# Storing the expert biases once per part instead of by column halves in an MoE encoder layer

## The diff under test

`bias_rows`, `bias_raw`, `bias_sel`, `item_row` and `row_number` go from 128 to 64 partitions. `b1` is loaded whole twice (partitions 0 to 31 for the high part, 32 to 63 for the low part) instead of in four pieces by column halves. ScalarE's rounding covers 64 partitions of 2048 elements instead of 128 of 1024, VectorE's subtraction one piece of 32 x 2048 instead of two of 32 x 1024, and the row numbers are written in two pieces instead of four. The four bias matmuls all use rows 0 to 63, where they used rows 0 to 63 and 64 to 127 in turn.

```diff
-        row_number = at("row_number", [P, 1], F32, c1 + 896)
+        row_number = at("row_number", [2 * NE, 1], F32, c1 + 896)
...
-        bias_raw = at("bias_raw", [P, 2, 512], F32, r1 + 57344)
-        bias_rows = at("bias_rows", [P, 2, 512], F32R, r1 + 81920)
+        bias_raw = at("bias_raw", [2 * NE, 2 * FF], F32, r1 + 57344)
+        bias_rows = at("bias_rows", [2 * NE, 2 * FF], F32R, r1 + 81920)
...
-        item_row = at("item_row", [P, GC], F32, r3 + 4096)
-        bias_sel = at("bias_sel", [P, P], F32R, r3 + 4352)
+        item_row = at("item_row", [2 * NE, GC], F32, r3 + 4096)
+        bias_sel = at("bias_sel", [2 * NE, P], F32R, r3 + 4352)
...
-            b1_halves = b1[0].rearrange("e (n h c) -> e h n c", h=2, c=512)
-            for q in range(4):
-                sp.dma_start(bias_raw[q * NE:(q + 1) * NE, :, :], b1_halves[:, q // 2]).then_inc(bias_in, 16)
+            for h in range(2):
+                sp.dma_start(bias_raw[h * NE:(h + 1) * NE, :], b1[0]).then_inc(bias_in, 16)
...
-            act.wait_ge(bias_in, 64)
-            act.activation(bias_rows[:, :, :], bias_raw[:, :, :], ACT.Copy).then_inc(bias_split_hi, 1)
+            act.wait_ge(bias_in, 32)
+            act.activation(bias_rows[:, :], bias_raw[:, :], ACT.Copy).then_inc(bias_split_hi, 1)
...
-                for q in range(4):
-                    quarter = slice(q * NE, (q + 1) * NE)
-                    step(dve.tensor_scalar(item_row[quarter, NE:NE + OVER],
-                                           ps[quarter, 5 * 512 + 256:5 * 512 + 256 + OVER], float(q * NE), None, ALU.add))
+                step(dve.tensor_copy(item_row[0:NE, NE:NE + OVER], ps[0:NE, 5 * 512 + 256:5 * 512 + 256 + OVER]))
+                step(dve.tensor_scalar(item_row[low, NE:NE + OVER], ps[low, 5 * 512 + 256:5 * 512 + 256 + OVER], float(NE),
+                                       None, ALU.add))
...
-                dve.tensor_tensor(bias_sel[:, :], row_number[:, :].to_broadcast([P, P]), row.to_broadcast([P, P]),
+                dve.tensor_tensor(bias_sel[:, :], row_number[:, :].to_broadcast([2 * NE, P]), row.to_broadcast([2 * NE, P]),
                                   ALU.is_equal).then_inc(bias_sel_ready, 1)
...
+            low = slice(NE, 2 * NE)
             dve.wait_ge(bias_split_hi, 1)
-            for q in (1, 3):
-                low = slice(q * NE, (q + 1) * NE)
-                dve.tensor_tensor(bias_rows[low, :, :], bias_raw[low, :, :], bias_rows[low, :, :].bitcast(F32), ALU.subtract
-                                  ).then_inc(bias_split_lo, 1)
-            for q in range(4):
-                quarter = slice(q * NE, (q + 1) * NE)
-                last = dve.tensor_scalar(item_row[quarter, :], slot_iota[quarter, 0:GC], float(q * NE), None, ALU.add)
-            step(last)
+            dve.tensor_tensor(bias_rows[low, :], bias_raw[low, :], bias_rows[low, :].bitcast(F32), ALU.subtract
+                              ).then_inc(bias_split_lo, 1)
+            step(dve.tensor_copy(item_row[0:NE, :], slot_iota[0:NE, 0:GC]))
+            step(dve.tensor_scalar(item_row[low, :], slot_iota[low, 0:GC], float(NE), None, ALU.add))
...
                 for n in range(4):
-                    rows_h = slice((n % 2) * 2 * NE, (n % 2 + 1) * 2 * NE)
-                    last = pe.matmul(bank(n), bias_sel[rows_h, :], bias_rows[rows_h, n // 2, :], start=True, stop=False)
+                    last = pe.matmul(bank(n), bias_sel[:, :], bias_rows[:, n * 512:(n + 1) * 512], start=True, stop=False)
```

More of the change, by code:

```diff
@@ L678, in hi_part @@
                 elif q == 9:
-                    act.wait_ge(bias_split_lo, 2)
+                    act.wait_ge(bias_split_lo, 1)
                 act.activation(w_hi[slot(i, c) % HR][:, :], ring[slot(i, c)][:, :], ACT.Copy).then_inc(hi_done, 1)
@@ L1450, in first_product @@
                 if isinstance(i, int) and i == 0:
-                    pe.wait_ge(bias_split_lo, 2)
+                    pe.wait_ge(bias_split_lo, 1)
                 else:
@@ L1502, in list_items @@
                 pe.matmul(ps[0:1, 4 * 512 + 256:4 * 512 + 256 + OVER], e_iota[:, :], item_in[:, :], start=True, stop=True)
-                pe.matmul(ps[:, 5 * 512 + 256:5 * 512 + 256 + OVER], e_iota[:, :].to_broadcast([NE, P]),
+                pe.matmul(ps[0:2 * NE, 5 * 512 + 256:5 * 512 + 256 + OVER], e_iota[:, :].to_broadcast([NE, 2 * NE]),
                           item_in[:, :], start=True, stop=True).then_inc(over_done, 1)
```

## The program it belongs to

```python
logits = (hf @ w_router) + b_router
top_v, top_i = lax.top_k(logits, TOP_K)          # 4 of 32
...
def expert_block(args):
    xg, e = args
    a = xg @ w1[e] + b1[e]                       # (rows, 1024) @ (1024, 2048) + (2048,)
    glu, lin = a[:, :D_FF], a[:, D_FF:]
    glu = jnp.minimum(glu, SWIGLU_LIMIT)
    lin = jnp.clip(lin, -SWIGLU_LIMIT, SWIGLU_LIMIT)
    act = glu * jax.nn.sigmoid(SWIGLU_ALPHA * glu) * (lin + 1)
    return act @ w2[e] + b2[e]
```

## The kernel as it stood

| | |
|---|---|
| time, median of 3 runs | 1564.84 us (1562.41 to 1565.79) |
| profiled execution, its own time / span | 1565.79 us / 1564.0 us |
| granted TensorE clock, mean | 0.969 |
| busy: TensorE matmul / VectorE / ScalarE / GpSimd | 95% / 81% / 63% / 19% |
| chain that ended last, share of TensorE | 74%, of it 68% on L1442 and 1% on L1456 |
| matmuls on L1456 | 128, four for each of 32 items |
| split of a weight chunk: VectorE (L1117) / ScalarE (L680), mean | 2278 ns / 1910 ns |
| DMA from HBM over the span | 287 GB/s |

### Profiler output for the unedited kernel

One profiled execution on the slowest core, in us unless ns is written; L12 is line 12 of the kernel. 1 busy time (PEld: TensorE's weight loads), 2 busy tenths in 40 slices (PEclk: granted clock), 3 DMA queues, 4 the chain that ended last, 5 costly groups with the idle time before them and its releaser, 6 DMA issues.

```text
span 1564.0 us, 21636 instructions
## 1 busy us (share of the span) xinstructions
PE 1479.4 (95%) x7265; PEld 1199.3 (77%) x7265; DVE 1262.5 (81%) x1270; ACT 990.5 (63%) x798; POOL 303.6 (19%) x197
## 2 busy tenths in 40 slices
PE   5998888977899999999999999999999999999996
PEld 4886667865578888888888888888888888888885
DVE  5546776347689998899999999998999999999984
ACT  3343455124267777777777777777777777777763
POOL 1111032000022222222222222222222222222221
PEclk9999899977899999999999999999999999999998
DMA  5302000544399999999999999999999999999981
GB/s 192 108 1 108 1 1 0 202 192 169 117 378 371 376 370 383 376 357 368 382 381 373 364 370 371 370 384 375 364 372 376 371 380 370 367 362 381 370 322 28
DMA packets 88863, 449.74 MB, mean 288 GB/s; under 512 B 8994, under 2 KB 10018, under 8 KB 56068
## 3 DMA queue, kind: packets, MB, share of 16 engines
q1 hardware_dynamic: 80868, 421.32, 70.0%
q0 software_dynamic: 7392, 25.96, 7.2%
q10 hardware_dynamic: 576, 2.10, 0.3%
HBM read 432.57 MB, written 16.78 MB: 287 GB/s over the span
## 4 chain that ended last, share of the span: by engine, by line
PE 74%; DVE 2%; issue 1%; DMA 0%; ACT 0%; POOL 0%; DVEq 0%; POOLq 0%; ACTq 0%
PE ps L1442 68%; PE ps L1456 1%; PE ps L1424 1%; PE ps L1430 1%; PE ps L1417 1%; DVE w_lo L1117 1%; PE ps L1476 0%; DMA x_tok<-hf_rows,g_idx 0%; DVE lin L1137 0%; DVE bias_rows L1194 0%; DVE x_lo L1122 0%; DVE act_lo L1127 0%; POOL out L511 0%; DVE act_tok L1142 0%; DVE acc L1171 0%
## 5 line engine op out<-in xcount | busy, mean ns | idle before, releaser
L1117 DVE TENSOR_TENSOR w_lo<-w,w_hi 128x2048 fp32r<-128x2048 f32 x384 | 860.4, 2278 | 0.1
L680 ACT ACTIVATE w_hi<-w 128x2048 fp32r<-128x2048 f32 x384 | 713.7, 1910 | 102.1 <-PE ps L1442 102.1
L1442 PE MATMUL ps<-w_hi,x_hi 128*128 128x512 f32 x1024 | 291.0, 406 | 0.5 <-DVE w_lo L1117 0.5
L1442 PE MATMUL ps<-w_lo,x_hi 128*128 128x512 f32 x1024 | 277.2, 393 | 0.0
L1442 PE MATMUL ps<-w_hi,x_lo 128*128 128x512 f32 x1024 | 276.6, 392 | 0.0
L510 POOL TENSOR_TENSOR tick<-half_pow 128x1 f32<-128x1 f32 x32 | 160.6, 5019 | 446.4 <-ACT y_tok L716 446.4
L1442 PEld LDWEIGHTS ps<-w_lo,x_hi 128*128 128x128 f32 x1024 | 194.0, 189 | 42.3
L1442 PEld LDWEIGHTS ps<-w_hi,x_lo 128*128 128x128 f32 x1024 | 193.7, 189 | 41.8
L1442 PEld LDWEIGHTS ps<-w_hi,x_hi 128*128 128x128 f32 x1024 | 183.9, 190 | 47.3 <-issue 14.5
L1442 PE MATMUL ps<-w_hi,act_hi 128*128 128x512 f32 x512 | 160.8, 395 | 4.9 <-DVE act_lo L1127 4.9
L1442 PE MATMUL ps<-w_hi,act_lo 128*128 128x512 f32 x512 | 160.3, 394 | 0.0
(11 more groups left out here) (234 smaller groups left out, 1555.0 us busy)
## 6 DMA issues: line engine op xcount, KB each, us to landing
w<-in_w SPq DMA_DIRECT2D x384, 1024.0 KB, 7.7
raw<-in_w_in SPq DMA_DIRECT2D x8, 1024.0 KB, 6.9
raw<-in_w_out SPq DMA_DIRECT2D x1, 4096.0 KB, 12.6
acc<-in_x SPq DMA_DIRECT2D x4, 512.0 KB, 5.5
hf_rows<-hf ACTq DMA_DIRECT2D x4, 512.0 KB, 5.8
out<-acc SPq DMA_DIRECT2D x4, 512.0 KB, 2.8
raw<-in_w_in SPq DMA_DIRECT2D x2, 512.0 KB, 8.3
x_tok<-hf_rows,g_idx POOLq DMA_INDIRECT x34, 8.0
```

Of the source, the lines that this page charges most:

```text
L680: act.activation(w_hi[slot(i, c) % HR][:, :], ring[slot(i, c)][:, :], ACT.Copy).then_inc(hi_done, 1)
L1117: dve.tensor_tensor(w_lo_at[slot(i, c)][:, :], at_c[:, :], w_hi[slot(i, c) % HR][:, :].bitcast(F32), ALU.subtract).then_inc(lo_done, 1)
L1442: last = pe.matmul(bank(b), lhs[:, k, :], rhs[:, cols], start=(begin and j == 0 and m == 0), stop=(end and j == len(pieces) - 1 and m == 2))
```

## A guess before measuring

The prediction took TensorE alone to bound the expert loop: 1564.8 us, plus 9.0 for the bias matmuls over 32 experts, minus 0.8 given back at the start and in the list stage, makes 1573.0 us; range 1567 to 1582.

## Timing with the edit

Run time went up by 0.90%.

| | before | after |
|---|---|---|
| time, median of 10 runs each | 1566.70 us (1562.41 to 1574.20) | 1581.46 us (1577.14 to 1583.76) |
| ratio, 95% interval | | 1.0090 (1.0074 to 1.0107) |
| profiled execution, its own time / span | 1565.79 / 1564.0 us | 1585.09 / 1583.3 us |
| granted TensorE clock, mean | 0.969 | 0.965 |
| busy: TensorE matmul / VectorE | 1479.4 / 1262.5 us | 1501.6 / 1261.1 us |

A forecast was written before the change was run, and what follows sets the result against it.

The forecast's parts named there:

- That TensorE alone sets the pace of the loop: Expert loop: the chain of waits is TensorE alone, so anything added to TensorE is paid once per expert, 32 times.
- That two of the four ran together before: Bias matmuls before the change: on two row halves in turn, two start at 530.76 and two near 531.11, 0.66 us together.
- the price of four in a row: Bias matmuls on rows 0 to 63, one after another: 4 x 0.231 = 0.92 us, adding 0.26 us per expert.
- the term in the sum: Loss taken for the four bias matmuls: 0.28 us per expert, 32 x 0.28 = 9.0 us in all.
- The allowance of some 0.1 us: Some 0.1 us more per expert if the short stall beside the half-height matmuls stays (12 matmuls behind: 2.95 us, not 2.77).
- an outer case: Bias matmuls in the expert loop: each pays a pair step of 0.35 us, giving about 1586 us.
- The saving at the start: VectorE's bias-row split and row numbering ahead of the first bias matmul get shorter, saving about 0.5 us.
- the one in the list stage: List stage: two steps fewer, saving about 0.3 us.
- The rival by which nothing is lost: Bias matmuls: four plain ones cost at most 0.08 us more per expert than pairs, about 1566 us; same time given 0.13.

## Looking back

### Why the prediction had the cause right and the size wrong

The main cause: the four bias matmuls of each expert used to lie on both row halves of TensorE and ran two at a time; the change puts all of them on rows 0 to 63, so they run one after the other. In the chain of waits they take 1.14 us per expert instead of 0.66, on the engine that alone sets the length of an expert's period, which grows from 35.90 to 36.38 us. With all four on rows 0 to 63 and nothing else changed, the kernel before took 1.0081 (1.0052 to 1.0109) times as long (in that form it leaves out the bias of half of the columns); the whole change measured 1.0090 (1.0074 to 1.0107).

- **That TensorE alone sets the pace of the loop, and that what is added there is paid once per expert, held.** After the change the chain through the loop is still TensorE only, and the period grew by just what the four matmuls grew by, 0.48 us.
- **That two of the four ran together before, held.** In the kernel before they started in two pairs, at 530.76 and 531.11 us. With three of them on one half and one on the other they took 0.90 us and the kernel 1.0055 (1.0038 to 1.0072) times as long, midway. The Trainium skill, page "TensorE: Matmul & The Clock Gate", section "Part 3: Packing small matmuls — row/col tiling", says that matmuls on different row groups run at once and start some 4 ns apart; the starts here agree, within 0.01 us.
- **The step that failed is the price of four in a row.** The prediction put it at 4 x 0.231 = 0.92 us from the products around them, against the 0.66 us measured for the two pairs, and settled on a loss of 0.28 us per expert; measured are 0.48 us. But 0.66 us is not two plain steps of 0.23: it holds stalls that come with the switch from matmuls 128 rows high to matmuls 64 rows high and back, and four in a row keep them. What the change adds is two more full steps of 0.24 us, on top of unchanged stalls: 1.14 - 0.66 = 0.48 us, 1.7 times the term in the sum. The prediction compared a figure with the stalls in it to one without. The allowance of some 0.1 us that it made for a stall was looked for in the 12 matmuls behind, and these take 2.95 us before and 2.94 after: that stall was there already. With bias operands 128 rows high in the kernel after, so that no switch occurs, the four in a row did take the 0.92 us that it had counted on, and the kernel took 1564.8 us against 1568.3 of the kernel before, run beside it: none of the loss.
- **The stalls were to be seen.** Two pairs started 0.35 us apart (530.76 and 531.11) where plain steps are 0.23 us; the prediction saw this and used it only for an outer case, where it charged every matmul with it (1586 us). In the kernel after it is 0.34 us once behind the switch, then 0.24 and 0.24, then 0.32 to the chunk.
- **The saving at the start held, the one in the list stage did not.** VectorE's path from the bias split to the first bias matmul got 0.6 us shorter, where 0.5 had been counted. Another 0.3 us was counted for the two steps fewer with which VectorE writes the row numbers of the overflow items. Their time did fall, from 0.85 to 0.41 us, but the chain runs through TensorE there (5.42 us in both kernels), so it gave nothing back. The bias matmuls of the first two experts run at the lower level of the granted clock (0.50 of 2.4 GHz, in both profiles) and lose 0.85 us each, 2.07 against 1.22 us, which had not been counted apart.
- **The sum with the sizes as measured:** 30 x 0.48 + 2 x 0.85 - 0.6 = 15.5 us; measured 14 us, with an interval of 1.0074 to 1.0107, that is 12 to 17 us. The profiled execution of the kernel after is longer by 19.3 us. Of that, about 2 us are there already when the loading of `b1` begins (277.9 against 276.0 us), the first step that the change touches. Another 3.3 us lie in the second expert's period (54.62 against 51.29 us), 0.85 of them in its bias matmuls. The rest of these 3.3 us was not taken apart: the granted clock was lower than in the other profile (0.94 against 0.97 over 420 to 476 us), but the kernel before with its four bias matmuls in another order, which is no slower, took 53.55 us for that period, also at 0.94. So most of that rest does not need the change.
- **The rival by which nothing is lost** (pairs so burdened by the switch that four plain matmuls cost no more) is close to what the kernel after does with bias operands 128 rows high, 0.92 us and no stalls around it. The change itself stays at a height of 64 rows, and so pays the stalls and the four steps.

### What to carry to other kernels

Matmuls of 64 rows are worth spreading over the two row halves, and what counts is how many lie on the fuller half. Where the matmuls around them are 128 rows high, padding them to full height with rows that add zero can be as good: here an item took 35.93 us with four full-height matmuls in a row, 35.90 with two pairs of half height, 36.38 with four half-height ones in a row. Before a short piece is priced by another kind of matmul, compare the starts at its two ends: here a step of 0.33 us among steps of 0.23 was a stall that came with the kind, not with the count.

### What the runs showed of the hardware

- Where matmuls of 64 rows stand between matmuls of 128 rows, the weights are not loaded ahead at the switch. The load starts together with its own matmul, after 0.36 us without a load, and the starts at the switch are 0.33 us apart; with 128 rows throughout the load starts 0.23 us ahead, beside the matmul before, and the starts are 0.23 us apart. For the way in and the way out together this costs some 0.4 us. It is not so for every other height: from 128 to 96 rows the load starts at 540.88 us, 0.23 us ahead of its matmul at 541.12. No run here tried other heights on purpose, so what sets the 64 rows apart is not shown.
- The two row halves behave as two streams. With the four bias matmuls of the kernel before in the order rows 0 to 63 twice, then rows 64 to 127 twice, the third matmul was recorded at 530.79 us with the first, and the second only at 531.13. The Trainium skill, page "TensorE: Matmul & The Clock Gate", section "Part 3: Packing small matmuls — row/col tiling", states that matmuls start and end strictly in the order of the program. The starts of this run differ from that by 0.34 us, so for the starts the measurement decides; the ends are modelled in the trace, and no run here shows their order.
